# LayerNorm affine and store of a mixer layer's output stage, emitted two tiles later

### What is the reference?

```python
def _layer_norm(t, g, b):
    tf = t.astype(jnp.float32)
    mu = jnp.mean(tf, axis=-1, keepdims=True)
    var = jnp.mean(jnp.square(tf - mu), axis=-1, keepdims=True)
    y = (tf - mu) * lax.rsqrt(var + LN_EPS)
    return (y * g.astype(jnp.float32) + b.astype(jnp.float32)).astype(t.dtype)
...
    att_x = _mla_attend_blocked(qn_x, qr_x, kn_all, kr_all, v_all)
    y_x = _mixer_out(px, att_x, conv_w, w_out_conv, w_out_mla, w_o)   # ends in merged @ w_o
    x_new = _layer_norm(DEEPNORM_ALPHA * x + gate_x[:, None, :] * y_x, ln_g, ln_b)
```

### What does the change do?

The loop body is split into `early(tt)`, from the matmuls to the normalise, and `late(tt)`, the gain, the bias and the store. `late` of a tile is appended after `early` of the tile two places on. The operations, their engines, shapes and buffers stay as they are.

```diff
-                for tt in range(16):
+
+                def early(tt):
                     s = tt % NS
                     ...
                     A("act", lambda e: e.activation(out=rr[s][:], in_=rr[s][:], func=AF.Identity,
                                                     bias=mv[s][:, 3:4], scale=mv[s][:, 2:3]),
                       reads=[("rr", s), ("mv2", s), ("mv3", s)], writes=[("rr", s)])
+
+                def late(tt):
+                    s = tt % NS
+                    A("pool", lambda e: e.tensor_tensor(out=rr[s][:], in0=rr[s][:], in1=lng[:], op=ALU.mult),
                       reads=[("rr", s), "lng"], writes=[("rr", s)])
                     A("pool" if tt % 2 == 0 else "dve",
+                      lambda e: e.tensor_tensor(out=rr[s][:], in0=rr[s][:], in1=lnb[:], op=ALU.add),
                       reads=[("rr", s), "lnb"], writes=[("rr", s)])
                     out_ops.append(A("sp", dma(out_d[tt * 128:(tt + 1) * 128, :], rr[s][:]), reads=[("rr", s)],
                                      dma=True))
+
+                SKEW = 2
+                for tt in range(16 + SKEW):
+                    if tt < 16:
+                        early(tt)
+                    if tt - SKEW >= 0:
+                        late(tt - SKEW)
```

More of the change, by code:

```diff
@@ L847, in build_program, with fn @@
                     pr = ("ybank", tt % 4)
-                    def fn(e, pa=pa, tt=tt):
+                    def fn(e):
                         for hf in range(2):
@@ L856, in build_program @@
                     A("pe", fn, writes=[pr])
-                    A("dve", lambda e, pa=pa, s=s: e.scalar_tensor_tensor(out=rr[s][:], in0=xs2[s][:], scalar=ALPHA,
-                                                                          in1=pa[:], op0=ALU.mult, op1=ALU.add),
+                    A("dve", lambda e: e.scalar_tensor_tensor(out=rr[s][:], in0=xs2[s][:], scalar=ALPHA,
+                                                              in1=pa[:], op0=ALU.mult, op1=ALU.add),
                       reads=[pr, ("xs2", s)], writes=[("rr", s)])
@@ L862, in build_program @@
                     for q in range(2):
-                        A("dve", lambda e, s=s, q=q: e.bn_stats(out=st6[s][:, q * 6:(q + 1) * 6],
-                                                                in_=rr[s][:, q * 512:(q + 1) * 512]),
+                        A("dve", lambda e, q=q: e.bn_stats(out=st6[s][:, q * 6:(q + 1) * 6],
+                                                           in_=rr[s][:, q * 512:(q + 1) * 512]),
                           reads=[("rr", s)], writes=[("st6", s, q)])
-                    A("dve", lambda e, s=s: e.bn_aggr(out=mv[s][:, 0:2], in_=st6[s][:]),
+                    A("dve", lambda e: e.bn_aggr(out=mv[s][:, 0:2], in_=st6[s][:]),
@@ L867, in build_program @@
                       reads=[("st6", s, 0), ("st6", s, 1)], writes=[("mv", s)])
-                    A("act", lambda e, s=s: e.activation(out=mv[s][:, 2:3], in_=mv[s][:, 1:2], func=AF.Sqrt,
-                                                         bias=consts[:, 1:2], scale=1.0),
+                    A("act", lambda e: e.activation(out=mv[s][:, 2:3], in_=mv[s][:, 1:2], func=AF.Sqrt,
+                                                    bias=consts[:, 1:2], scale=1.0),
                       reads=[("mv", s), "consts"], writes=[("mv2", s)])
-                    A("dve", lambda e, s=s: e.reciprocal(out=mv[s][:, 2:3], in_=mv[s][:, 2:3]),
+                    A("dve", lambda e: e.reciprocal(out=mv[s][:, 2:3], in_=mv[s][:, 2:3]),
@@ L872, in build_program @@
                       reads=[("mv2", s)], writes=[("mv2", s)])
-                    A("dve", lambda e, s=s: e.scalar_tensor_tensor(out=mv[s][:, 3:4], in0=mv[s][:, 0:1], scalar=-1.0,
-                                                                    in1=mv[s][:, 2:3], op0=ALU.mult, op1=ALU.mult),
+                    A("dve", lambda e: e.scalar_tensor_tensor(out=mv[s][:, 3:4], in0=mv[s][:, 0:1], scalar=-1.0,
+                                                              in1=mv[s][:, 2:3], op0=ALU.mult, op1=ALU.mult),
@@ L875, in build_program @@
                       reads=[("mv", s), ("mv2", s)], writes=[("mv3", s)])
-                    A("act", lambda e, s=s: e.activation(out=rr[s][:], in_=rr[s][:], func=AF.Identity,
-                                                         bias=mv[s][:, 3:4], scale=mv[s][:, 2:3]),
+                    A("act", lambda e: e.activation(out=rr[s][:], in_=rr[s][:], func=AF.Identity,
+                                                    bias=mv[s][:, 3:4], scale=mv[s][:, 2:3]),
                       reads=[("rr", s), ("mv2", s), ("mv3", s)], writes=[("rr", s)])
-                    A("pool", lambda e, s=s: e.tensor_tensor(out=rr[s][:], in0=rr[s][:], in1=lng[:], op=ALU.mult),
+                def late(tt):
+                    s = tt % NS
+                    A("pool", lambda e: e.tensor_tensor(out=rr[s][:], in0=rr[s][:], in1=lng[:], op=ALU.mult),
@@ L880, in build_program @@
                       reads=[("rr", s), "lng"], writes=[("rr", s)])
                     A("pool" if tt % 2 == 0 else "dve",
-                      lambda e, s=s: e.tensor_tensor(out=rr[s][:], in0=rr[s][:], in1=lnb[:], op=ALU.add),
+                      lambda e: e.tensor_tensor(out=rr[s][:], in0=rr[s][:], in1=lnb[:], op=ALU.add),
                       reads=[("rr", s), "lnb"], writes=[("rr", s)])
```

### What did one profiled run look like?

How to read it: one execution, slowest core, us unless ns; L and a number is a source line. 1 busy time by engine, 2 the same in 40 slices (tenths; PEclk the granted TensorE clock), 3 DMA queues, 4 the chain that set the end, 5 groups by cost and what they waited for, 6 DMA issues and landing times.

```text
span 939.5 us, 10879 instructions; the slowest of 8 cores (930.3 to 939.5 us)
## 1 busy us (share of the span) xinstructions
PE 807.2 (86%) x3567; PEld 364.9 (39%) x3567; DVE 440.1 (47%) x491; ACT 441.2 (47%) x540; POOL 114.3 (12%) x75
## 2 busy tenths in 40 slices
PE   4977398667999999999987999998999999976730
PEld 4976143222333333333323444443444444332210
DVE  0004379494555454555543367543343343254464
ACT  1114116204999999999983422233333322121221
POOL 1120200000000000000001245100000000035544
PEclk9998699877999999999997999999999999987765
DMA  7991636300000000000007555404111100344332
GB/s 230 289 300 28 167 116 142 135 0 0 18 17 13 17 17 18 18 18 12 17 17 207 164 153 155 112 23 113 46 45 46 45 1 1 96 150 162 132 132 90
DMA packets 59590, 81.34 MB, mean 87 GB/s; under 512 B 3472, under 2 KB 45456, under 8 KB 58256
## 3 DMA queue, kind: packets, MB, share of 16 engines
q1 hardware_dynamic: 59536, 80.65, 29.3%
HBM read 65.70 MB, written 8.39 MB: 79 GB/s over the span
## 4 chain that ended last, share of the span: by engine, by line
PE 43%; ACT 28%; DVE 7%; DMA 7%; issue 7%; POOL 5%; SPq 2%; DVEq 0%; ACTq 0%; POOLq 0%
PE pbd L277 27%; ACT pt L618 25%; POOL rr L879 4%; DMA xs<-x 3%; PE pbd L798 3%; PE pbd L811 3%; PE modps L305 2%; SPq L182 2%; PE pbk L277 2%; DMA wukv_st<-w_ukv 1%; DVE st L863 1%; DMA wuq_st<-w_uq 1%; DVE rr L857 1%; DMA wa<-w_ada 1%; PE pbk L417 1%
## 5 line engine op out<-in xcount | busy, mean ns | idle before, releaser
L277 PE MATMUL pbd<-hxT,wbf 128*128 128x512 bf16 x1152 | 258.3, 383 | 10.9 <-DVE scratch L118 10.9
L618 ACT ACTIVATE pt<-Sps 128x1024 bf16<-128x1024 f32 x288 | 264.4, 1427 | 1.3 <-PE Sps L603 1.3
L603 PE MATMUL Sps<-qT,kT 128*128 128x512 bf16 x576 | 172.9, 383 | 4.6 <-DVE scratch L118 4.6
L626 PE MATMUL accp<-pt,Vaug 128*128 128x512 bf16 x576 | 171.9, 379 | 1.5 <-ACT pt L618 1.5
L277 PEld LDWEIGHTS pbd<-hxT,wbf 128*128 128x128 bf16 x1152 | 113.6, 99 | 150.5 <-issue 17.7
L635 DVE RECIPROCAL rden<-accp 64x512 f32<-64x512 f32 x32 | 107.4, 3355 | 105.0 <-PE accp L626 105.0
L852 PE MATMUL pbd<-wo_bf,merged 128*128 128x512 bf16 x256 | 69.0, 438 | 24.6 <-DVE rr L857 22.4
L603 PEld LDWEIGHTS Sps<-qT,kT 128*128 128x128 bf16 x576 | 55.8, 97 | 75.1 <-issue 7.8
L626 PEld LDWEIGHTS accp<-pt,Vaug 128*128 128x128 bf16 x576 | 38.2, 96 | 104.3 <-issue 103.1
L879 POOL TENSOR_TENSOR rr<-rr,lng 128x1024 f32<-128x1024 f32 x16 | 37.5, 2343 | 282.7 <-ACT rr L876 282.7
L305 PE MATMUL modps<-cs,wa 128*128 128x2 f32 x256 | 54.9, 353 | 17.5 <-DMA wa<-w_ada 17.5
(11 more groups left out here) (104 smaller groups left out, 696.9 us busy)
## 6 DMA issues: line engine op xcount, KB each, us to landing
wst<-w_in SPq DMA_DIRECT2D x39, 512.0 KB, 5.6
xs<-x SPq DMA_DIRECT2D x32, 512.0 KB, 7.3
wa<-w_ada SPq DMA_DIRECT2D x8, 1024.0 KB, 9.9
out<-rr SPq DMA_DIRECT2D x16, 512.0 KB, 2.8
wag<-w_ada SPq DMA_DIRECT2D x8, 512.0 KB, 4.6
rdsw<-rden SPq DMA_DIRECT2D x32, 128.0 KB, 2.2
stg<-w_o SPq DMA_DIRECT2D x8, 512.0 KB, 6.3
kT<-krot SPq DMA_DIRECT2D x8, 288.0 KB, 5.7
```

Source lines behind the costliest of these rows:

```text
L277: ins = e.matmul(ps_ap, lhsT=wbf[b][:, kc, m0:m1], rhs=rhs[kc], start=(kc == 0), stop=(kc == 7))
L603: ins = e.matmul(Sps[s][:, j * 512:(j + 1) * 512], lhsT=kT[h][:, kt * 128:(kt + 1) * 128], rhs=qT[h][:, qc * 512:(qc + 1) * 512], start=Tr ...
L618: A("act", lambda e: e.activation(out=pt[p][:], in_=Sps[s][:], func=AF.Exp, scale=SM_SCALE), reads=[("S", s)], writes=[("pt", p)])
L626: ins = e.matmul(acc, lhsT=Vaug[:, kt, vbase:vbase + 128], rhs=pt[p][:, j * 512:(j + 1) * 512], start=(kt == 0), stop=(kt == 17))
```

### How fast was the old version?

| what | value |
|---|---|
| median of the runs | 938.6 us (938.33 to 938.88) |
| the profiled execution's own time | 940.65 us |
| its span, slowest core (core 2) | 939.5 us |
| spans of the 8 cores | 930.3 to 939.5 us |
| granted TensorE clock, by core | 0.928 to 0.941 |
| TensorE busy (matmul) | 807.2 us, 86% |
| ScalarE busy | 441.2 us, 47% |
| VectorE busy | 440.1 us, 47% |
| GpSimd busy | 114.3 us, 12% |

### Did it help?

Change in run time: -3.4%.

The changed kernel takes 909.5 us (median, 907.2 us the fastest) against 941.1 us for the kernel before, measured beside it in the same rounds. The ratio is 0.966, with a 95% interval of 0.9635 to 0.9685. The medians are of all executions; a few of them, of both kernels, ran in the chip's slower state and are left out of the ratio. All eight cores gained: their spans went from 930 to 940 us down to 901 to 909 us.

What follows compares the result with a forecast made beforehand. The prediction took a loop through three engines in the output stage as the bound. Gains of 6.1 us at its start, 15 us in six pairs and some 1 us in the tail, about 22 off 938.6, gave 917 us; range 907 to 925.

Steps and rivals of the forecast that it cites:

- What set the pace before: Output stage: a loop through three engines, 13.70 us a pair of tiles, not matmuls or GpSimd's throughput, sets the pace.
- The start of the stage: Output stage: the third tile's residual can start at 832.5 instead of 838.66, a gain of 6.1 us.
- The pairs: Output stage: six pairs at 11.2 instead of 13.7 us, nearly all with a 2.3 us GpSimd wait, give 15 us.
- The time: Whole kernel: 917 us, range 907 to 925 us; chance of faster by over 2% 0.64.
- The all-exclusive rival: Output stage: exclusion holds for all VectorE's large operations too, pairs of 11.6 us, 919 us; no separate chance given.
- The tail: From the last pair's residual to the span's end: 18.6 us, to get some 1 us shorter.
- TensorE keeps up: Output stage: TensorE, busy 9.3 us a pair at clock 0.75, should keep up; shorter pauses should not lower its clock.

### Why was the prediction right, and one term too small?

**Main cause.** Before, VectorE's queue held the odd tile's bias add right behind that tile's own statistics, so VectorE waited 4.8 us a pair for GpSimd's gain multiply, and GpSimd then waited for the next tile's residual, statistics and normalise, which stood behind that add. GpSimd's operations of one pair in the kernel before:

```profile
871.36 2.35 POOL L879 TENSOR_TENSOR rr<-rr,lng 128x1024 f32<-128x1024 f32 x1 [6.56 <-ACT rr L876]
873.86 2.36 POOL L882 TENSOR_TENSOR rr<-rr,lnb 128x1024 f32<-128x1024 f32 x1
876.17 2.34 POOL L879 TENSOR_TENSOR rr<-rr,lng 128x1024 f32<-128x1024 f32 x1
```

The even tile's residual began at 866.05, its gain multiply 5.3 us later; GpSimd's three operations took 7.2 us, and the odd add 1.2 us more, until the next residual at 879.76: a loop of 13.70 us. The change puts the add behind the statistics of later tiles and breaks the loop: 9.51 us a pair. With the odd add and its store moved and the even tiles left as they were the kernel took 0.9796 of the time before, with the stores moved alone 1.0001, with all of it moved 0.966. So the add is the cause, and the even tiles' later stores are what lets its whole gain through: left in place, they delay the odd tiles' stores behind even ones in SyncE's queue and return 12 us as waits for the `rr` buffers.

**What set the pace before: right.** The prediction named the loop, not the matmuls and not GpSimd's throughput. With half of the matmuls left out the kernel before took 0.998 of its time, with the same 13.7 us a pair.

**The start of the stage: right.** The third tile's residual was expected 6.1 us earlier, since no odd add stands ahead of it any more; it came 6.3 us earlier.

**The pairs: right in kind, too long by 1.7 us each.** The step was that one whole GpSimd operation (2.3 us) would stand in front of a two-operand VectorE instruction in nearly every pair, so that a pair takes 11.2 us rather than VectorE's own 9.1. The exclusion is real: with the 128x1 shift (minus the mean times the reciprocal) rewritten so that it has one tensor operand, it took 0.21 us beside GpSimd instead of 0.95, and a pair 8.87 us. But it cost 0.64 us a pair, for two reasons that the trace shows. The shift reached GpSimd's multiply near its end and waited 0.79 us, not a whole operation. And at the odd add VectorE came first, by 0.19 us, so that it was GpSimd that waited 0.9 us. That wait is GpSimd's and not VectorE's, but it may come back through the shift: it moves GpSimd's next multiply, and with it the end for which the shift waits. As an estimate from the rows, the multiply would have ended at about 845.9 instead of 846.82 without it, and the shift, which started at 845.88, would hardly have waited. No run shows this by itself. Six pairs gave 24.8 us where 15 us had been put. That is 9.8 us more. Less the 1 us that the tail did not give, it is the 9 us between the 22 us predicted and the 31 us between the two spans.

**The time: in the range, but near its edge.** It came out at 909.5 us, for a range of 907 to 925 us around 917. The sum had started from 938.6 us; taken off that, the measured 31.0 us would give 907.6 us. That the time lies 2.5 us inside rests in part on the kernel before, which had a median of 941.1 us in the rounds of the comparison.

**The all-exclusive rival: wrong.** The prediction put 919 us for the case that all of VectorE's large operations, the residual too, exclude GpSimd's. The residual has one operand in PSUM, and it took 1.21 us beside a running GpSimd add. The Trainium skill's page "SBUF — State Buffer", section "Who interferes with whom", states the rule in this form: a VectorE instruction with two SBUF inputs contends with a GpSimd instruction that reads SBUF, one with at most one SBUF input does not, outside the two-port modes. The traces agree on all of it that they can show: shift and bias add (two SBUF inputs) waited, residual, bn_stats and reciprocal did not.

**The tail: 1 us expected, nothing measured.** From the 15th tile's residual to the end it is 18.7 us, as before. The last tile's shift, which had waited 2.0 us for GpSimd before, is free of it now. But the last odd add but one waited 2.1 us for GpSimd, and GpSimd's last multiply, on which the last add and store hang, 1.0 us for that add.

**TensorE keeps up: right.** Its granted clock rose from 0.75 to 1.00 in the pairs, as its pauses fell from 4.4 us to about 1 us. The pairs don't depend on it: with half of the matmuls the changed kernel ran at 0.66 to 0.86 and still took 0.967 of the time before.

### What carries over to other kernels?

In an in-order queue look for the instruction that waits for a slow engine and for what stands behind it without needing that result. If the slow engine's next input comes from there, the two form a loop whose length is the sum of both parts (here 5.3 + 7.2 + 1.2 us), and moving the waiting instruction behind the next tile's work can win back about the idle time before it (here 4.2 of 4.8 us a pair). Move the stores along, since one store queue passes on every delay to the stores behind it. When the overlap puts VectorE beside GpSimd, count the VectorE instructions with two SBUF operands, even the 128x1 ones, and ask at what moment they meet GpSimd: here a shift waited 0.79 us in a pair of 9.51 us with everything two tiles later, and 1.27 us in a pair of 10.18 us with a distance of one tile, where it met another GpSimd operation.

### What did the runs show of the hardware?

Waiting for the other engine is recorded as busy time: the mean of GpSimd's bias add rose from 2350 to 3007 ns and that of the 128x1 shift from 306 ns (the last 14 tiles) to 565 ns (all 16), with no idle time ahead of either that would tell. A group's mean that grows between two kernels with the same shapes may hide a wait.

The chain of work can name a releaser that doesn't limit. In the changed kernel it alternates between VectorE and a tile's 16 matmuls (start, duration, what):

```profile
856.28 1.22 DVE rr L858
857.63 3.63 PE pbd L853 x16
861.26 1.22 DVE rr L858
```

Halving these matmuls left the pairs at 9.5 us. The matmuls refill the one of four PSUM buffers that the residual at 856.28 has just read, for the tile four places on, so the residual at 861.26 does not need them. They merely end as it starts, and it starts where VectorE's own add before it ends (860.12 + 1.21 = 861.33).
